# The decode tokens' keys and values from raw f32 weights, in four column groups

### What does this kernel compute?

```python
h = _rmsnorm(x, g_mix)                        # (tokens, 1024); scaled per token afterwards in the kernel
q_m, k_m, v_m, o_m, i_pre, f_pre, q_a, k_a, v_a = _split_cols(h @ w_in)   # k_m, v_m: 512 columns each
c_new = w_c[..., None, None] * c + jnp.einsum('bhs,bhsd,bhsv->bhdv', w_s, kb, vb)
```

### Which lines change?

The decode tokens' product of three, on 128 stationary tokens of which 32 are used, is replaced by plain f32 products. VectorE makes `x_dec`, the 32 raw decode tokens times the gain. For each of the 8 weight chunks TensorE multiplies the 32 stationary tokens by the raw chunk in four quarters of 256 columns, and quarter q goes to partitions 32q to 32q+31 of `v_bank` (four column groups of the array). Each chunk's product stands in the plan just ahead of the chunk's split, and the residue waits until the raw chunk has been read. The readers of the keys and values take them in two halves each. The attention window's four products get other halves of the PSUM banks, and the waits that guard the banks and the side tokens' buffer change accordingly.

```diff
 def make_plan():
     def split(kind, *numbers):
-        return [("w", JOBS.index((kind, n))) for n in numbers]
+        return [step for n in numbers for step in [("kv_dec", n)] * (kind == "kv") + [("w", JOBS.index((kind, n)))]]
...
-    plan += [("kv", T_DEC), ("cols", SET_DEC), ("kw", T_DEC), ("vt", T_DEC), ("gates", 1), ("ms", X_PRE0), ("rows", 1)]
+    plan += [("cols", SET_DEC), ("kw", T_DEC), ("vt", T_DEC), ("gates", 1), ("ms", X_PRE0), ("rows", 1)]
...
-    kva_bank = [work[0], work[1], k_bank, v_bank]
+    kva_bank = [work[0][:, 0:2 * P], work[1][:, 0:2 * P], k_bank[:, 0:2 * P], k_bank[:, 2 * P:4 * P]]
+
+    def dec_quarter(q):
+        return v_bank[q * DEC:(q + 1) * DEC, 0:2 * DK]
...
         elif i == X_SIDE:
-            eng.wait_ge(v_ps, T_DEC + 1)
+            eng.wait_ge(kva_ps, 4)
+            eng.wait_ge(gates_ps, 1)
...
-            elif step == "kv":
-
-                i, slot, at = tile_x(T_DEC)
-                pe.wait_ge(x_lo_made, 2 * i + 2)
-                pe.wait_ge(kva_sb, 4)
-                for c in range(KC):
-                    pe.wait_ge(w_lo_made, split_upto("kv", c))
-                    for out, col, done in ((k_bank, 0, k_ps), (v_bank, MW, v_ps)):
-                        ins = split_product(pe, out[:], x_hi[slot][:, c, at], x_lo[slot][:, c, at], kv_hi[:, c, col:col + MW], kv_lo[:, c, col:col + MW], c == 0, c == KC - 1)
-                        if c == KC - 1:
-                            ins.then_inc(done, 1)
+            elif step == "kv_dec":
+
+                c = n
+                pe.wait_ge(kv_in[c], 16)
+                pe.wait_ge(x_dec_made, c // (KC // 2) + 1)
+                for q in range(4):
+                    ins = pe.matmul(dec_quarter(q), x_dec[:, c, :], kv_raw[:, c, q * 2 * DK:(q + 1) * 2 * DK], start=c == 0, stop=c == KC - 1)
+                    if c == KC - 1 and q == 1:
+                        ins.then_inc(k_ps, 1)
+                ins.then_inc(kv_dec_read if c < KC - 1 else v_ps, 1)
...
+                if n == X_SIDE:
+                    dve.wait_ge(x_in[1][half], 16)
+                    dve.tensor_tensor(x_dec[:, part, :], x_raw[1][:, part, 0:DEC], gains[:, 0, part].unsqueeze(2).to_broadcast([P, KC // 2, DEC]), ALU.mult).then_inc(x_dec_made, 1)
+                    dve.wait_ge(x_dec_made, half + 1)
...
+                if JOBS[n][0] == "kv":
+                    if JOBS[n][1] < KC - 1:
+                        dve.wait_ge(kv_dec_read, JOBS[n][1] + 1)
+                    else:
+                        dve.wait_ge(v_ps, 1)
```

More of the change, by code:

```diff
@@ L357, in program @@
     sel = area("sel_sb", [HEADS, HEADS, P])
-    C, C_dec, C_dec_fin = (area(n, [P, HEADS, VA]) for n in ("C", "C_dec", "C_dec_fin"))
+    C, C_dec = (area(n, [P, HEADS, VA]) for n in ("C", "C_dec"))
+    x_dec = Place(nc, area.next, SBUF_BYTES)("x_dec", [P, KC, DEC])
+    C_dec_fin = area("C_dec_fin", [P, HEADS, VA])
     v_dec, kT_decm = area("v_dec", [P, HEADS, VA]), area("kT_decm", [P, HEADS, DEC])
@@ L402, in program @@
     k_ps, v_ps, kw_sb, k_kept, vt_sb, upd_ps, C_sb, own_ones = sems("k_ps v_ps kw_sb k_kept vt_sb upd_ps C_sb own_ones")
+    x_dec_made, kv_dec_read = sems("x_dec_made kv_dec_read")
     kva_ps, kva_sb, qs_ps, qs_sb, kT_ps, kT_sb, o_step = sems("kva_ps kva_sb qs_ps qs_sb kT_ps kT_sb o_step")
@@ L711, in _ @@
             elif step == "vt":
-                t, r = n, rows_of(n)
+                t = n
                 _, rs_col, _, _ = cols_of(t)
@@ L722, in _ @@
                     act.wait_ge(upd_ps, t - 1)
-                act.activation(v_of(t)[0:r, :, 0:DK], v_bank[0:r, :].rearrange("p (h d) -> p h d", h=HEADS), ACT.Copy, scale=rs_col[0:r]).then_inc(vt_sb, 1)
+                if t == T_DEC:
+                    act.activation(v_dec[0:DEC, 0:2, 0:DK], dec_quarter(2).rearrange("p (h d) -> p h d", h=2), ACT.Copy, scale=rs_col[0:DEC])
+                    act.activation(v_dec[0:DEC, 2:4, 0:DK], dec_quarter(3).rearrange("p (h d) -> p h d", h=2), ACT.Copy, scale=rs_col[0:DEC]).then_inc(vt_sb, 1)
+                else:
+                    act.activation(v_of(t)[:, :, 0:DK], v_bank[:].rearrange("p (h d) -> p h d", h=HEADS), ACT.Copy, scale=rs_col[:]).then_inc(vt_sb, 1)
             elif step == "kw" and n in (T_DEC, T_OWN, T_OWN + 1):
-                t, r = n, rows_of(n)
+                t = n
                 _, rs_col, _, _ = cols_of(t)
-                k_to = vt[0][0:r, :, 0:DK] if t == T_DEC else k_own[t - T_OWN][:]
+                act.wait_ge(kw_sb, t + 1)
                 if t == T_DEC:
                     act.wait_ge(made, 1)
-                act.wait_ge(kw_sb, t + 1)
-                act.activation(k_to, k_bank[0:r, :].rearrange("p (h d) -> p h d", h=HEADS), ACT.Copy, scale=rs_col[0:r]).then_inc(k_kept, 1)
+                    act.activation(vt[0][0:DEC, 0:2, 0:DK], dec_quarter(0).rearrange("p (h d) -> p h d", h=2), ACT.Copy, scale=rs_col[0:DEC])
+                    act.activation(vt[0][0:DEC, 2:4, 0:DK], dec_quarter(1).rearrange("p (h d) -> p h d", h=2), ACT.Copy, scale=rs_col[0:DEC]).then_inc(k_kept, 1)
+                else:
+                    act.activation(k_own[t - T_OWN][:], k_bank[:].rearrange("p (h d) -> p h d", h=HEADS), ACT.Copy, scale=rs_col[:]).then_inc(k_kept, 1)
             elif step == "kva_out":
@@ L736, in _ @@
                 act.wait_ge(rs_cols_sb, 1)
-                act.activation(kva[n][0:r, :], kva_bank[n][0:r, 0:2 * P], ACT.Copy, scale=rs_cols[0:r, 4 * n:4 * n + 1]).then_inc(kva_sb, 1)
+                act.activation(kva[n][0:r, :], kva_bank[n][0:r], ACT.Copy, scale=rs_cols[0:r, 4 * n:4 * n + 1]).then_inc(kva_sb, 1)
             elif step == "kT" and n == 0:
@@ L901, in _ @@
                 pe.wait_ge(kw_sb if step == "k" else vt_sb, t)
+                if step == "v" and t == 1:
+                    pe.wait_ge(kw_sb, 1)
+                    pe.wait_ge(k_kept, 1)
                 if step == "k" and t == 1:
-                    pe.wait_ge(k_kept, 1)
+                    pe.wait_ge(kva_sb, 4)
                 if step == "k" and t > T_OWN:
@@ L931, in _ @@
                 i, at = ((X_MAIN, slice(0, P)), (X_MAIN, slice(P, OWN)), (X_SIDE, slice(DEC, SIDE)), (X_SIDE, slice(0, P)))[n]
-                project(kva_bank[n][:, 0:2 * P], lambda c: (x_hi[i % 2][:, c, at], x_lo[i % 2][:, c, at]),
+                project(kva_bank[n], lambda c: (x_hi[i % 2][:, c, at], x_lo[i % 2][:, c, at]),
                         lambda c: (group_hi[0][:, c, :], group_lo[0][:, c, :]), i, lambda c: split_upto("kva", c // (KC // 2), c % (KC // 2))).then_inc(kva_ps, 1)
@@ L1229, in _ @@
                     dve.wait_ge(upd_ps, t - 1)
-                dve.tensor_tensor(kw[t % 2][0:r], k_bank[0:r, :].rearrange("p (h d) -> p h d", h=HEADS),
-                                  k_col[0:r].unsqueeze(2).to_broadcast([r, HEADS, DK]), ALU.mult).then_inc(kw_sb, 1)
+                if t == T_DEC:
+                    dve.tensor_tensor(kw[0][0:DEC, 0:2], dec_quarter(0).rearrange("p (h d) -> p h d", h=2),
+                                      k_col[0:DEC, 0:2].unsqueeze(2).to_broadcast([DEC, 2, DK]), ALU.mult)
+                    dve.tensor_tensor(kw[0][0:DEC, 2:4], dec_quarter(1).rearrange("p (h d) -> p h d", h=2),
+                                      k_col[0:DEC, 2:4].unsqueeze(2).to_broadcast([DEC, 2, DK]), ALU.mult).then_inc(kw_sb, 1)
+                else:
+                    dve.tensor_tensor(kw[t % 2][:], k_bank[:].rearrange("p (h d) -> p h d", h=HEADS),
+                                      k_col[:].unsqueeze(2).to_broadcast([P, HEADS, DK]), ALU.mult).then_inc(kw_sb, 1)
             elif step == "C":
```

### Where does the old version spend its time?

How to read it: one execution, slowest core, us unless ns; L and a number is a source line. 1 busy time by engine, 2 the same in 40 slices (tenths; PEclk the granted TensorE clock), 3 DMA queues, 4 the chain that set the end, 5 groups by cost and what they waited for, 6 DMA issues and landing times.

```text
span 607.7 us, 9923 instructions; the slowest of 8 cores (602.4 to 607.7 us)
## 1 busy us (share of the span) xinstructions
PE 580.3 (95%) x3895; PEld 518.3 (85%) x3895; DVE 360.8 (59%) x726; ACT 278.5 (46%) x535; POOL 112.2 (18%) x100
## 2 busy tenths in 40 slices
PE   1898999999999999999999999999999999999993
PEld 1887787777777777889879889999999999999992
DVE  3885647474766557535254347698888455355464
ACT  4874434243343336223156457565555344354562
POOL 0504211203040404000001414332222010010021
PEclk9999899999999999999999999999999999999996
DMA  8774602020202020200305605375555555555401
GB/s 207 258 208 93 202 0 71 2 70 1 71 1 71 1 70 1 72 0 27 139 1 172 212 1 208 105 258 191 175 185 191 179 181 184 192 174 188 159 2 71
DMA packets 26206, 69.77 MB, mean 115 GB/s; under 512 B 2752, under 2 KB 11624, under 8 KB 25264
## 3 DMA queue, kind: packets, MB, share of 16 engines
q1 hardware_dynamic: 26160, 69.14, 35.4%
HBM read 67.37 MB, written 1.86 MB: 114 GB/s over the span
## 4 chain that ended last, share of the span: by engine, by line
PE 89%; DVE 3%; DMA 3%; ACT 2%; POOL 1%; issue 0%; SPq 0%; DVEq 0%; ACTq 0%; POOLq 0%
PE bank L100 25%; PE bank L102 24%; PE bank L101 24%; PE state_sums L946 3%; PE bank L856 2%; DMA group_raw<-w_group 2%; PE bank L1001 1%; PE bank L884 1%; PE bank L885 1%; POOL x_sq L623 1%; DMA x_raw<-x_pre 1%; DVE group_lo L1153 1%; PE bank L1012 1%; PE bank L921 1%; PE bank L1065 1%; PE bank L873 1%
## 5 line engine op out<-in xcount | busy, mean ns | idle before, releaser
L100 PE MATMUL bank<-kv_hi,x_hi 128*128 128x512 f32 x272 | 111.5, 410 | 0.0
L1369 DVE TENSOR_TENSOR slab_lo<-slab_raw,slab_hi 128x1024 fp32r<-128x1024 f32 x76 | 103.6, 1385 | 11.8 <-ACT slab_hi L802 11.8
L102 PE MATMUL bank<-kv_hi,x_lo 128*128 128x512 f32 x272 | 107.9, 397 | 0.0
L101 PE MATMUL bank<-kv_lo,x_hi 128*128 128x512 f32 x272 | 107.6, 396 | 0.0
L802 ACT ACTIVATE slab_hi<-slab_raw 128x1024 fp32r<-128x1024 f32 x82 | 85.1, 1054 | 35.3 <-DMA slab_raw<-slabs 34.9
L100 PE MATMUL bank<-h_hi,slab_hi 128*128 128x260 f32 x320 | 90.6, 283 | 0.0
L102 PE MATMUL bank<-h_hi,slab_lo 128*128 128x260 f32 x320 | 90.5, 283 | 0.0
L101 PE MATMUL bank<-h_lo,slab_hi 128*128 128x260 f32 x320 | 90.3, 282 | 0.0
L623 POOL TENSOR_TENSOR x_sq<-x_sq 128x512 f32<-128x512 f32 (+3 forms) x32 | 50.4, 1574 | 186.9 <-ACT x_sq L658 167.5
L102 PE MATMUL bank<-u_hi,slab_lo 128*128 128x260 f32 x256 | 72.4, 283 | 0.0
L100 PE MATMUL bank<-u_hi,slab_hi 128*128 128x260 f32 x256 | 72.4, 283 | 0.0
(11 more groups left out here) (310 smaller groups left out, 1072.4 us busy)
## 6 DMA issues: line engine op xcount, KB each, us to landing
slab_raw<-slabs SPq DMA_DIRECT2D x82, 512.0 KB, 4.3
x_raw<-x_pre SPq DMA_DIRECT2D x14, 512.0 KB, 5.0
group_raw<-w_group SPq DMA_DIRECT2D x6, 1024.0 KB, 8.4
kv_raw<-w_kv SPq DMA_DIRECT2D x8, 512.0 KB, 10.4
x_raw_main<-x_main SPq DMA_DIRECT2D x2, 520.0 KB, 8.2
x_raw<-x_main SPq DMA_DIRECT2D x2, 520.0 KB, 4.6
x_now<-x_main SPq DMA_DIRECT2D x1, 1040.0 KB, 8.6
y<-x_now SPq DMA_DIRECT2D x4, 260.0 KB, 2.2
```

The lines of the kernel that those rows point to most:

```text
L100: pe.matmul(out, w_hi, x_hi, start=first, stop=False)
L101: pe.matmul(out, w_hi, x_lo, start=False, stop=False)
L102: return pe.matmul(out, w_lo, x_hi, start=False, stop=last)
L1369: dve.tensor_tensor(slab_lo[n % RING][:], slab_raw[n % RING][:], slab_hi[n % RING][:], ALU.subtract).then_inc(slab_lo_made, 1)
```

### What were the times without the change?

| | before |
|---|---|
| time, median of 3 runs (lowest to highest) | 610.05 us (608.86 to 610.52) |
| span of the profiled execution, slowest core | 607.7 us |
| TensorE busy | 580.3 us (95%) |
| VectorE busy | 360.8 us (59%) |
| ScalarE busy | 278.5 us (46%) |
| GpSimd busy | 112.2 us (18%) |
| TensorE's share of the chain that ended last | 89% |

### Faster or slower?

The edit cost 0.99% of the run time.

The changed kernel took 615.36 us (median of 4 runs, 614.36 to 615.56) against 609.59 us (608.86 to 610.52) of the kernel before, beside it: a ratio of 1.0099, 95% interval 1.0080 to 1.0118, so 5.8 us slower. The profiled execution spans 613.4 us, against 607.7. Some executions, of the kernel before too, took several per cent longer at a lower granted clock; the ratios of the experiments, and the times of the last two, leave them out.

What follows compares the result with a forecast made beforehand. Until about 62.8 us the path was taken to run through the first stage, via prompt block 0's load chain. Removing 11 us gains nothing, delayed load adds 3.3 us, restart 0: 613.4 us, range 610.4 to 617.4.

Steps and rivals of the forecast that it cites:

- the 11 us taken from TensorE: Old decode product, 44.60 to about 55.7 us: removing it only widens an idle gap, sum of squares stays at 60.14.
- What the new products delay: Ahead of 44.80 us: four chunks at 0.9 us, 3.6 us less some 0.3 slack, delay prompt block 0's load.
- sum of +3.3 us: Delay of prompt block 0's load by four chunks; about +1.5 with full overlap, +6.8 with none.
- TensorE's restart after a longer wait: After the gap ahead of the sum of squares: costs about 1.7 us again, so no difference counted.
- The term of 0 us: Restart at lower clock over 62 to 66 us: no difference counted, since a longer gap should cost about the same.
- The way to the other side: Not slower: full overlap, no lower-clock restart, +1.5 less 1.7, about 609.9 us; faster 0.10, within 0.3% 0.24.
- its upper end: Top of the predicted range, 617.4 us; with no overlap of the column groups the delay is about +6.8 us.

Runs made afterwards that it cites:

- the last two: Changed kernel with loads behind prompt block 0 held back: 614.65 and 615.0 us, ratio 1.0111; same plus 40 unread products: 611.71, 611.77, 612.92 us, ratio 1.0070.

### Why was the prediction half right?

The measured 5.8 us have two main causes. TensorE, no longer filled by the old decode product, waits for the tokens of prompt block 0 twice, 5.5 to 8.6 us ahead of the block's gates and 1.3 to 1.6 us ahead of its sum of squares, and from the sum of squares on 7 to 10 us of the path run at half clock on seven of the eight cores and 3.4 on the eighth; in the kernel before it was 3.4 us there on the slowest core and none on the others. That is 3.3 us by the mean of the cores. And the new products that stand ahead of the last query projections delay the load of that block by 2.4 us on the mean and 2.6 on the slowest core. With the loads behind block 0 held back, TensorE kept busy by 40 products whose results nobody reads made the first part vanish: from the sum of squares to the end it took 546.3 us, against 549.2 with the same hold and no such products, 549.4 in the changed kernel and 546.1 before. With the products of four chunks left out, the load could start 1.6 us sooner on the mean, and the time fell by 1.9 us.

- **That the 11 us taken from TensorE were not on the path: right.** With 42 of the 48 old products left out of the kernel before, and nothing else changed, it took 612.93 us instead of 609.35.
- **What the new products delay: right in mechanism, too dear in price.** The prediction put 0.9 us on a chunk, half of the 1.77 us that four f32 products of 256 columns would take one after the other; two chunks took 1.00 us and three 1.43, so 0.5 us each. The four column groups overlap nearly in full, about 3.6 times faster than in a row. The Trainium skill's page "TensorE: Matmul & The Clock Gate", section "Measured speedup vs the span model", gives 2.38 times for three column groups; the 3.6 for four here agrees with such an overlap. The prediction's sum of +3.3 us measured +2.59, although TensorE also waited 1.32 us for the transfer of weight chunk 1, a term that it hadn't: the raw chunk is needed as soon as it lands, where the old product came much later. Part of that wait cost nothing, since TensorE was about 1 us ahead in that execution (a step just before, at 22.55 us in the kernel before, ran at 21.51). From the load to the sum of squares it took 15.42 us against 15.34 on the slowest core, as the prediction held, but 0.5 us more on the mean of the cores from the end of the last query projection.
- **That TensorE's restart after a longer wait costs about the same as before: this is the step that failed.** It was priced by the one row with a low clock in the trace before, 3.4 us at half clock after a wait of 1.80 us, and taken as a fixed cost of a wait. In the changed kernel the slowest core waited 8.10 us, ran 4.2 us of gate products at half clock and waited another 1.34 us; the low stretch on the path behind that was 10.2 us and lost 5.1 us instead of 1.7. The term of 0 us was one of 3.1 to 3.4. In the kernel before with 42 of its 48 old products left out, and nothing of the change in it, the stretch from the sum of squares to the end took 549.3 us, against 546.1: 3.2 us for the clock without the new products. The long wait is not the whole of it: on three cores of the changed kernel the clock was full again by the sum of squares, and 3.4 or 6.8 us at half clock followed the short wait of 1.3 to 1.6 us alone. Why the stretch is 3.4 us on one core and 6.8 or more on another stays open.
- **The way to the other side**, that the four groups overlap in full and the half clock goes away: the overlap came nearly true, 0.5 us a chunk against 0.44, but the half clock not only stayed, it lasted longer.

That the range held the time is partly luck: its upper end stood for products that run one after another, not for a longer stretch at half clock. The first error was too dear by 0.7 us and the second too cheap by over 3; the likeliest value, 613.4 us, missed by 2.0. The granted clock on the slowest core was 0.50 through 56 to 72 us, though TensorE was busy again from 62.81 us on, and full behind 73 us. The page named above, section "What's actually happening", says that TensorE's throttled state is the default and that activity releases it; the trace agrees, but here the release came only after 10.2 us of work behind the last wait.

### What carries over to other kernels?

Work taken off a starved TensorE is not free of cost: where it filled a wait, ask what clock the next dependent stretch will get, on every core. The one low stretch that a trace happens to have is no price for another wait: here some waits of 1.2 to 2.2 us at full clock were followed by 3.4 or 6.8 us at half clock, and two waits in a row by up to 10.2 us. Products that move ahead of the last reader of a buffer are paid in full by the load that waits for this buffer, however cheap they are. And a loosened wait can let later loads start at once; look at whose transfer they run beside.

### What did the runs show of the hardware?

- The length of a wait did not settle what the clock did behind it. In the kernel before, waits of 1.00 and 1.02 us ahead of the sum of squares left it at full and one of 1.80 us led to 3.4 us at half clock; with TensorE kept busy by unread products and the later loads held back one of 1.17 us did the same. Some 20 us into the kernel before, core 3 had 3.4 us at half clock behind a wait of 3.01 us, and core 4 none behind one of 3.04 us ahead of the same work (core 3 first, then core 4):

```profile
20.92 0.68 PE L873 MATMUL bank<-x_sq,consts_sb 128*128 128x260 f32 x2 [3.01 <-POOL x_sq L623]
22.00:26.00 4.00, 4.00 (x23) 4.00 (x22) 4.00 (x8) 3.97 (x13) 2.19 (x3) 0.57 0.87 331
...
20.90 0.68 PE L873 MATMUL bank<-x_sq,consts_sb 128*128 128x260 f32 x2 [3.04 <-POOL x_sq L623]
22.00:26.00 4.00, 4.00 (x36) 4.00 (x35) 4.00 (x8) 3.97 (x12) 2.20 (x3) 1.00 0.78 293
```

- The full clock was still granted for the first 2 us of work behind the wait of 1.80 us; the low stretch came after.
- The load of a block can take half as long again or more on one core than on its neighbour. With 3 MB more queued right behind block 0, the core of each pair (0/1, 2/3, 4/5, 6/7) that started later needed 6.5 to 8.2 us from the free buffer to the rounding in the kernel with 40 unread products in the wait, the other, with the same 3 MB behind its own block, 4.1 to 4.7. With these 3 MB held back, no core took over 5.6. So a core's own queue alone does not explain it; that the neighbour's loads do is argued from this pattern and not shown by a run. Two rows stand against a simple rule: in the kernel before, with no such loads behind, one core took 6.4 us, and with four chunks left out besides, the slower core of the pair 2/3 (6.5 us against 5.7) was the one that started 0.1 us earlier. The Trainium skill's page "HBM Reference", section "Specifications (TRN2)", says that the two cores of a domain share its bandwidth; that the pairs seen here are these domains is not shown by a run. It stays open why the slow cores of that kernel took longer than the 6.3 to 7.0 us of the three slow cores of the changed kernel.
